# Sample recurrent states updated ahead of the prompt's recurrent blocks instead of behind them

## The chip, the cores and the metric

One core of a Trainium2 chip runs the whole program. The metric is device microseconds of one execution, from its start to its end; less is better.

## The reference, cut to what matters

One inference step of a two-layer decoder trunk for a prompt of 512 tokens and 8 sample sequences of one token each. The first layer mixes attention (over cached latent rows for the samples) with a gated recurrent head group. For each of 4 recurrent heads there is a 128 x 128 state:

```python
o_c = einsum('btha,bhav->bthv', qe_c, S)
S = dec_c[..., None] * S + einsum('btha,bthv->bhav', kd_c, v_c)
...
o = o * rsqrt(mean(o * o) + RMS_EPS) * g_out
return (o * silu(g_raw)), s_fin
```

The prompt runs this over 32 chunks of 16 tokens from a zero state. Each of the 8 samples starts from a state that is read from memory, takes one step, and its new state is an output. The samples' attention reads 32 cached pages for each sample; every page is loaded twice, once laid out for the scores and once for the values.

## The kernel before

The program is written by hand for five engines, with semaphores. All matrix work of the feed-forward parts streams weight units of 512 KB through three buffers; a weight unit is split by ScalarE (`split_hi`) and VectorE (`split_lo`) into a high and a low part before TensorE multiplies by it. `prefetch(n)` on both engines splits unit n + 3.

The change lies between the input projection of the first mixer (`ab_in`, 22 units) and its output projection (`ab_out`). In between the stages are `queries`, `hgrn`, `keys` and `prompts`.

**Sample attention as filler.** The attention of the samples is cut into slots. At named places every engine calls `sample_to(end)` and does its part of all slots up to `end`. TensorE works in slots 3, 7, 11, ... on a score quad (`scores`, L1685: 24 matmuls over 4 jobs, of 2 pages each) and from slot 23 on, every fourth slot, on a value quad (`values`, L1700: 16 matmuls); each sample's softmax begins at its slot 16, 32, and so on. Score pages go into a ring of 8 jobs `s_raw` (SyncE's queue issues the loads), value pages into a ring of 8 jobs `v_raw` (GpSimd's queue three jobs of four, SyncE's the fourth). A job may be loaded again once the quad that last used its place is done, so the rings hold two quads.

**hgrn.** For each of 16 blocks m (4 heads by 4 blocks of 128 tokens): `block_scores` turns keys and values and multiplies them (L1772 to L1774), ScalarE keeps them, VectorE spreads the values (`masked`), `outer` (L1784) makes 8 chunk products, VectorE adds them into a ring of states one behind the other (L1285, 8 for a block), and TensorE forms the block's outputs (L1808, L1814), which ScalarE and VectorE take out (L813, L1264). Slots 0 to 64 are spread over the 16 blocks, 4 to each.

**The sample states, behind the blocks.** VectorE lays the 8 samples' keys and values side by side (`kv_pad`), TensorE turns both (L1823), GpSimd clears `q_bd`, ScalarE copies the keys (L821) and VectorE spreads the values to `v_bd` (L1304). Then in three sets (3, 3 and 2 units, `STATE_SETS`) TensorE makes outer products into banks 0 to 2 (L1843), and VectorE updates the states with them (L1315, 32 updates of 128 x 128). TensorE multiplies the states by the queries (`outputs`, L1833, twice 32 matmuls). GpSimd loads the states and stores them in turn with value pages: two states ahead of the blocks, six behind them, since their memory is that of work buffers of the blocks. Slots 65 to 73 fall in this stage.

**The norm.** ScalarE squares, takes one logarithm (L829) and one exponential (L831) for the samples' outputs and the prompt's together; VectorE scales, TensorE turns back (L1857 the samples', L1860 the prompt's), VectorE gates, ScalarE and VectorE split for the output projection. Slots 74 to 83 fall here. `keys` (from L1876, slots 84 to 95) and `prompts` (prompt attention, the other slots) follow, then `ab_out`.

`sample_queries` (VectorE, behind `masked(1)`) writes the samples' own keys and clears and fills `q_s`, which slot 3 needs.

## Time and profile before

| | us |
|---|---|
| median of 3 runs (lowest, highest) | 2275.16 (2272.53, 2280.35) |
| profiled execution | 2284.63 |
| its span, first to last instruction | 2282.9 |
| TensorE busy | 2185.3 (96 %) |
| VectorE busy | 1036.6 (45 %) |
| ScalarE busy | 730.8 (32 %) |
| GpSimd busy | 120.2 (5 %) |

The page says that TensorE is busy nearly throughout. That mean hides the stretch of the mixer from 550 to 890 us, where the engines alternate and the pages of the cache are moved. Stage by stage one reads that stretch in the windows view (busy time of each engine, granted TensorE clock as a share of full speed, busy share of the DMA engines, GB/s), and then the timelines of single engines. A timeline row is: start, duration, engine, line, operation, tiles, count, and in brackets the idle time before it and what ended it.

### The profile page before, as it was taken

How to read it: one execution, taken by the hardware profiler on the slowest of the kernel's cores; microseconds unless marked ns; L12 is line 12 of the kernel's file. 1: busy time of each engine (PE TensorE's matmuls, PEld its weight loads, DVE VectorE, ACT ScalarE, POOL GpSimd, SP SyncE). 2: the span in 40 equal slices, each digit the busy share in tenths (PEclk: the TensorE clock that was granted, in tenths of full speed). 3: DMA queues.
4: the chain of work that ended last, by engine and by line, in shares of the span. 5: the costliest groups of instructions: out<-in, count | busy, mean ns of one | idle time of the engine just before them, and what ended most of it. 6: DMA issues, size and time to landing. Idle time of an engine off the chain costs nothing.

```text
span 2282.9 us, 46816 instructions
## 1 busy us (share of the span) xinstructions
PE 2185.3 (96%) x18285; PEld 2072.4 (91%) x18285; DVE 1036.6 (45%) x2002; ACT 730.8 (32%) x1292; POOL 120.2 (5%) x226
## 2 busy tenths in 40 slices
PE   8999999998776789999999999999999999999997
PEld 8999999997443458999999999999999999999997
DVE  5444434366654344544433444443446664444333
ACT  6222223354212333422222232222232233222222
POOL 0000000001234241000000000000000000000000
PEclk9999999998887789999999999999999999999999
DMA  4222223234799872222222222222322222222222
GB/s 162 92 92 92 92 102 100 81 125 147 213 265 279 236 212 93 84 92 92 92 92 100 97 91 91 92 92 92 102 92 92 92 93 92 88 87 91 94 100 75
DMA packets 101037, 261.98 MB, mean 115 GB/s; under 512 B 14385, under 2 KB 49218, under 8 KB 100866
## 3 DMA queue, kind: packets, MB, share of 16 engines
q1 hardware_dynamic: 89746, 228.83, 31.6%
q0 software_dynamic: 11184, 31.69, 4.7%
q8 instruction: 72, 1.18, 0.2%
q14 instruction: 35, 0.29, 0.0%
HBM read 255.29 MB, written 5.16 MB: 114 GB/s over the span
## 4 chain that ended last, share of the span: by engine, by line
PE 61%; DVE 1%; ACT 0%; issue 0%; DVEq 0%; ACTq 0%
PE bank L279 20%; PE bank L278 20%; PE bank L280 20%; PE bank L1929 1%; PE bank L1908 0%; PE bank L303 0%; DVE sb_x L1012 0%; PE bank L1921 0%; PE bank L1700 0%; PE bank L1943 0%; DVE sb_x L373 0%; ACT L312 0%; ACT sb_t L343 0%; DVE sb_h_lo L351 0%; ACT sb_h_hi L338 0%
## 5 line engine op out<-in xcount | busy, mean ns | idle before, releaser
L278 PE MATMUL bank<-sb_h_hi,sb_w_hi 128*128 128x260 f32 x3552 | 1005.9, 283 | 9.8 <-DVE sb_h_lo L1471 8.2
L279 PE MATMUL bank<-sb_h_lo,sb_w_hi 128*128 128x260 f32 x3552 | 1007.1, 284 | 0.0
L280 PE MATMUL bank<-sb_h_hi,sb_w_lo 128*128 128x260 f32 x3552 | 1003.8, 283 | 0.0
L250 ACT ACTIVATE sb_w_hi<-sb_raw 128x1024 fp32r<-128x1024 f32 x339 | 359.7, 1061 | 1260.8 <-PE bank L280 1257.1
L278 PEld LDWEIGHTS bank<-sb_h_hi,sb_w_hi 128*128 128x128 f32 x3552 | 668.5, 188 | 11.5 <-DVE sb_w_lo L256 8.3
L280 PEld LDWEIGHTS bank<-sb_h_hi,sb_w_lo 128*128 128x128 f32 x3552 | 671.4, 189 | 0.0
L279 PEld LDWEIGHTS bank<-sb_h_lo,sb_w_hi 128*128 128x128 f32 x3552 | 668.1, 188 | 0.2
L256 DVE TENSOR_TENSOR sb_w_lo<-sb_raw,sb_w_hi 128x1024 fp32r<-128x1024 f32 x339 | 415.3, 1225 | 382.4 <-ACT sb_w_hi L250 381.6
L279 PE MATMUL bank<-sb_a_lo,sb_w_hi 128*128 128x260 f32 x1408 | 399.1, 283 | 0.0
L278 PE MATMUL bank<-sb_a_hi,sb_w_hi 128*128 128x260 f32 x1408 | 398.7, 283 | 0.0
L280 PE MATMUL bank<-sb_a_hi,sb_w_lo 128*128 128x260 f32 x1408 | 397.7, 282 | 0.0
L280 PEld LDWEIGHTS bank<-sb_a_hi,sb_w_lo 128*128 128x128 f32 x1408 | 265.1, 188 | 0.0
L278 PEld LDWEIGHTS bank<-sb_a_hi,sb_w_hi 128*128 128x128 f32 x1408 | 264.9, 188 | 0.0
L279 PEld LDWEIGHTS bank<-sb_a_lo,sb_w_hi 128*128 128x128 f32 x1408 | 264.5, 188 | 0.0
L980 DVE TENSOR_TENSOR sb_t<-bank,sb_t 128x260 f32<-128x260 f32 x176 | 75.3, 429 | 261.1 <-PE bank L280 258.3
L972 DVE TENSOR_TENSOR sb_t<-bank,sb_r 128x260 f32<-128x260 f32 x176 | 74.4, 425 | 221.3 <-PE bank L280 200.7
L466 POOL DMA_DIRECT2D sb_v_raw<-in_cache x192 | 103.8, 541 | 195.0 <-PE bank L1700 176.2
L1685 PE MATMUL bank<-sb_s_raw,sb_q_s 96*32 96x256 f32 x768 | 60.1, 449 | 16.0 <-DMA sb_s_raw<-in_cache 8.8
L278 PE MATMUL bank<-sb_m_hi,sb_w_hi 128*128 128x260 f32 x256 | 73.2, 286 | 0.8 <-DVE sb_m_lo L1454 0.8
L279 PE MATMUL bank<-sb_m_lo,sb_w_hi 128*128 128x260 f32 x256 | 73.2, 286 | 0.0
L280 PE MATMUL bank<-sb_m_hi,sb_w_lo 128*128 128x260 f32 x256 | 73.0, 285 | 0.0
L985 DVE TENSOR_TENSOR sb_a_lo<-sb_t,sb_a_hi 128x260 f32 (+1 forms) x176 | 67.1, 423 | 0.0
(279 smaller groups left out, 1556.3 us busy)
## 6 DMA issues: line engine op xcount, KB each, us to landing
sb_raw<-in_w SPq DMA_DIRECT2D x339, 512.0 KB, 3.5
sb_s_raw<-in_cache SPq DMA_DIRECT2D x256, 144.0 KB, 4.7
sb_v_raw<-in_cache POOLq DMA_DIRECT2D x192, 128.0 KB, 5.3
sb_v_raw<-in_cache SPq DMA_DIRECT2D x64, 128.0 KB, 5.8
sb_x<-in_x SPq DMA_DIRECT2D x4, 520.0 KB, 6.2
out_y<-sb_x SPq DMA_DIRECT2D x8, 260.0 KB, 2.3
sb_st<-in_state POOLq DMA_DIRECT2D x8, 256.0 KB, 8.2
out_state_s<-sb_st POOLq DMA_DIRECT2D x8, 256.0 KB, 5.7
```

The source lines that it names most:

```text
L250: nc.scalar.activation(w_hi[slot][:], raw[slot][:], ACT.Copy).then_inc(S("w_hi_done"), 1)
L256: nc.vector.tensor_tensor(w_lo[slot][:], raw[slot][:], w_hi[slot][:], ALU.subtract).then_inc(S("w_lo_done"), 1)
L278: nc.tensor.matmul(out, wh, xh, start=first and c == 0, stop=False)
L279: nc.tensor.matmul(out, wh, xl, start=False, stop=False)
L280: mm = nc.tensor.matmul(out, wl, xh, start=False, stop=last and c == chunks - 1)
L466: eng.dma_start(slots[k % RING][0:rows, j, :], dram["cache"][bass.ds(page_numbers[j], 1), lo:lo + rows * width].rearrange("a (p w) -> (a p ...
L972: dve.tensor_tensor(t1[:, half[hf]], pair(g, hf), r[:, half[hf]], ALU.mult) \
L980: dve.tensor_tensor(t3[:, half[hf]], pair(g + 1, hf), t2[:, half[hf]], ALU.mult) \
L985: dve.tensor_tensor(a_lo[:, ff, half[hf]], t3[:, half[hf]], a_hi[:, ff, half[hf]], ALU.subtract) \
L1685: last = mm(out, q_s[0:SR, i, c, :], s_raw[(COLG * n + j) % RING][0:SR, :, c * P:(c + 1) * P], start=q % 2 == 0 and c == 0, stop=q % 2 == ...
L1929: last = mm(bank[3][:, b * P:(b + 1) * P], v_t[:, k, vals], prob_t[:, tri(b) + k, :], start=k == 0, stop=k == b)
```

## The change

All 8 states now lie where the value pages' ring lies (`v_raw`), so they can be loaded in front of the blocks, and no value page is loaded until all 8 have been stored. The state stage moves as a whole between `queries` and the blocks; its slots become 1 to 9, the blocks' become 10 to 73. `w_uk` moves to the memory of the block states. The samples' own keys (`own_rows`) and `kv_pad` (`state_rows`) are written during the last two units of `ab_in`; the rest of `sample_queries` comes ahead of the states. The samples' norm and gate run ahead of block 0, with their own logarithm and exponential; the prompt's norm stays behind the blocks with its own. The split of weight unit 95 moves from the last head of `queries` to block 3, and SyncE loads unit 98 behind the cache pages instead of ahead of them. The engines' instructions of the state stage are otherwise the old ones; VectorE gets one copy more (`vs_t`). Not shown below: the removed copies of the moved code, and the matching lines of the other engines.

```diff
@@ -164,13 +164,12 @@
             return at_h + n * TOK
 
         q_t, = tiles_at(R(0), ("q_t", [P, HEADS, NT]))
+        st = tiles_at(R(8), *[(f"st{b}", [P, BH, P]) for b in range(BATCH_D)])
         v_raw = tiles_at(R(8), *[(f"v_raw{i}", [P, JOB, KV_LORA]) for i in range(RING)])
-        w_uk, = tiles_at(R(8) + 4 * JOB * KV_LORA * 4, ("w_uk", [NOPE, HEADS, KV_LORA]))
         assert RING * JOB * KV_LORA * 4 <= 8 * TOK
...
-        kv_pad, ks_t, os_sb = tiles_at(work, ("kv_pad", [P, 2, BH, CG]), ("ks_t", [P, P]), ("os_sb", [P, P]))
+        v_bd, q_bd = tiles_at(at_blk + 2 * BH * P * 4, ("v_bd", [P, BATCH_D, P]), ("q_bd", [P, BH, BATCH_D * CG]))
+        w_uk, = tiles_at(at_blk + 2 * BH * P * 4, ("w_uk", [NOPE, HEADS, KV_LORA]))
+        assert BH * P == CH_ROW * P and BATCH_D * P + BH * BATCH_D * CG == 2 * CH_BLK * P == HEADS * KV_LORA
+        ks_t, vs_t = tiles_at(at_r, ("ks_t", [P, P]), ("vs_t", [P, P]))
@@ -410,14 +408,17 @@
         HALF_B = BATCH_D // 2
 
 
+        def after_state(u):
+            return u + 2
+
         def after_hgrn(m, part):
-            return 4 * m + part + 1
-
-        def after_state(u):
-            return 65 + u + 1
+            return 9 + 4 * m + part + 1
 
         def after_norm(n):
             return 73 + n + 1
+
+        def after_sample_mix(n):
+            return 81 + n + 1
 
@@ -494,6 +495,10 @@
                         sp.wait_ge(S("w_lo_done"), 3 * i + (n_first + k - 2))
                         sp.dma_start(raw[k][:].rearrange("p c m -> p (c m)"), dram["w"][3 * i + (n_first + k)]) \
                             .then_inc(S(f"w_loaded{k}"), 16)
+
+            def load(n):
+                sp.wait_ge(S("w_lo_done"), n - 2)
+                sp.dma_start(raw[n % 3][:].rearrange("p c m -> p (c m)"), dram["w"][n]).then_inc(S(f"w_loaded{n % 3}"), 16)
 
             sp.dma_start(gain[:], dram["gain"]).then_inc(S("gain_loaded"), 16)
@@ -514,7 +519,9 @@
             numbers = page_numbers(sp, 0, COLG)
             for k in range(COLG):
                 load_job(sp, "s", k, numbers[k])
-            stream(n_mid, n_cache)
+            stream(n_mid, n_cache - 3)
+            load(n_cache - 3)
+            load(n_cache - 2)
 
             sp.wait_ge(S("half_done"), 2 * U0["ukv"])
             for k in range(COLG, S_JOBS + LAG):
@@ -523,9 +530,10 @@
                         numbers = page_numbers(sp, k, 4)
                     load_job(sp, "s", k, numbers[k % 4])
                 if k >= LAG and (k - LAG) % 4 == 3:
-                    if k - LAG == RING - 1:
-                        sp.wait_ge(S("q_lat_mm"), 1)
+                    if k - LAG == COLG - 1:
+                        sp.wait_ge(S("st_stored"), 16 * BATCH_D)
                     load_job(sp, "v", k - LAG, page_numbers(sp, k - LAG, 1)[0])
+            load(n_cache - 1)
             stream(n_cache, N_UNITS)
             for hf in range(2):
                 for d in range(0, KC, 2):
@@ -566,31 +574,22 @@
                 pool.memset(att[i][:], 0.0).then_inc(S("att_zeroed"), 1)
             pool.wait_ge(S("half_done"), 2 * U0["uq"])
             pool.dma_start(w_uk[:], dram["w_uk"]).then_inc(S("w_uk_loaded"), 16)
-            pages_to(LAG - 4)
-            pool.wait_ge(S("ckv_stored"), 16)
-            pool.wait_ge(S("q_s_ready"), Q_S_STEPS)
-            state_in(0)
-            state_in(1)
+            for b in range(BATCH_D):
+                state_in(b)
             pool.wait_ge(S("q_lat_mm"), 1)
+            pool.memset(q_bd[:], 0.0).then_inc(S("q_cleared"), 1)
+            pool.wait_ge(S("s_step"), BH * HALF_B)
+            for b in range(HALF_B):
+                pool.dma_start(dram["state_s"][b], st[b][:]).then_inc(S("st_stored"), 16)
+            pool.wait_ge(S("s_step"), BH * BATCH_D)
+            pool.wait_ge(S("os_mm"), 1)
+            for b in range(HALF_B, BATCH_D):
+                pool.dma_start(dram["state_s"][b], st[b][:]).then_inc(S("st_stored"), 16)
+            pool.wait_ge(S("st_stored"), 16 * BATCH_D)
             for m in range(HG):
                 pages_to(after_hgrn(m, 3))
             pool.wait_ge(S("final_kept"), BH)
-            pool.wait_ge(S("o_mm"), HG)
-            state_in(2)
-            state_in(3)
-            pool.memset(q_bd[:], 0.0).then_inc(S("q_cleared"), 1)
-            pool.wait_ge(S("o_squared"), HG)
-            for b in range(HALF_B, BATCH_D):
-                state_in(b)
             pool.dma_start(dram["state_p"], s_fin[:]).then_inc(S("s_fin_stored"), 16)
-            pages_to(after_state(3))
-            pool.wait_ge(S("s_step"), BH * HALF_B)
-            for b in range(HALF_B):
-                pool.dma_start(dram["state_s"][b], st[b][:]).then_inc(S("st_stored"), 16)
-            pages_to(after_state(7))
-            pool.wait_ge(S("s_step"), BH * BATCH_D)
-            for b in range(HALF_B, BATCH_D):
-                pool.dma_start(dram["state_s"][b], st[b][:]).then_inc(S("st_stored"), 16)
             pages_to(SLOTS)
             pool.wait_ge(S("s_done"), BATCH_D * QUADS)
             pool.dma_start(w_uv[:], dram["w_uv"]).then_inc(S("w_uv_loaded"), 16)
@@ -735,8 +734,8 @@
                         if n >= 2:
                             act.wait_ge(S("q_ready"), n - 1)
                         act.activation(t2[NOPE:NOPE + ROPE, half[hf]], t1[NOPE + ROPE:P, half[hf]], ACT.Copy).then_inc(S("q_moved"), 1)
-                    if h in (2, 5, 7):
-                        prefetch(n0 + (2, 5, 7).index(h))
@@ -799,8 +798,26 @@
                     act.activation(ke[:, h, o_block(h, b)], kd[:, h, o_block(h, b)], ACT.Square, accum_out=o_ss[:, m:m + 1]) \
                         .then_inc(S("o_squared"), 1)
 
+                act.wait_ge(S("kv_turned"), 1)
+                act.activation(ks_t[:], O_BANK[:, 0:P], ACT.Copy).then_inc(S("ks_kept"), 1)
+                act.wait_ge(S("q_cleared"), 1)
+                act.activation(q_bd[:, :, 0:BATCH_D * CG:CG + 1], z_q[:, :, SEQ:NT], ACT.Copy).then_inc(S("q_spread"), 1)
+                for u in range(-1, BATCH_D):
+                    sample_to(after_state(u))
+                act.wait_ge(S("os_mm"), 1)
+                act.activation(os_sb[:], bank[3][:, 0:P], ACT.Copy).then_inc(S("os_kept"), 1)
                 keep(0)
                 keep(1)
+                act.wait_ge(S("os_kept"), 1)
+                act.activation(os_sq[:], os_sb[:], ACT.Square, accum_out=o_ss[:, HG:HG + 1]).then_inc(S("os_squared"), 1)
+
+                def norm_factors(cols, n):
+                    act.activation(o_fac[:, cols], o_ss[:, cols], ACT.Ln, bias=cst[:, C_EPS:C_EPS + 1], scale=1.0 / DK).then_inc(S("o_log"), 1)
+                    act.wait_ge(S("o_log"), n)
+                    act.activation(o_fac[:, cols], o_fac[:, cols], ACT.Exp, scale=-0.5).then_inc(S("o_factor"), 1)
+
+                act.wait_ge(S("os_squared"), 1)
+                norm_factors(slice(HG, HG + 1), 1)
                 for m in range(HG):
                     h, b = divmod(m, BLOCKS)
                     if m + 2 < HG:
...
@@ -1104,6 +1111,35 @@
                         dve.wait_ge(S("silus"), 1)
                         dve.tensor_scalar(z_q[:, :, SEQ:NT], z_q[:, :, SEQ:NT], DK ** -0.5, None, ALU.mult).then_inc(S("gates_ready"), 1)
                         dve.scalar_tensor_tensor(qe, qe, DK ** -0.5, lgf[:], op0=ALU.mult, op1=ALU.mult).then_inc(S("gates_ready"), 1)
+                    if u == 20:
+                        own_rows()
+                    if u == 21:
...
+                    dve.memset(kv_pad[:], 0.0).then_inc(S("pad_step"), 1)
+                    dve.wait_ge(S("pad_step"), 1)
+                    dve.tensor_copy(kv_pad[:, 0, :, 0:BATCH_D], k_s[:]).then_inc(S("pad_step"), 1)
+                    dve.tensor_copy(kv_pad[:, 1, :, 0:BATCH_D], z_i[:, :, SEQ:NT]).then_inc(S("pad_step"), 1)
 
                 factor_ready(READS["ab"])
                 for u in range(AB_UNITS):
...
@@ -1254,9 +1279,36 @@
                         dve.wait_ge(S("att_zeroed"), 3)
                     dve.copy_predicated(att[m % 3][:], intra, bank[m % 2][:, 2 * P:3 * P]).then_inc(S("att_masked"), 1)
 
+                dve.wait_ge(S("kv_turned"), 1)
+                dve.tensor_copy(vs_t[:], V_BANK[:, 0:P]).then_inc(S("vs_kept"), 1)
+                sample_queries()
+                dve.wait_ge(S("q_lat_mm"), 1)
+                dve.wait_ge(S("vs_kept"), 1)
+                dve.tensor_tensor(v_bd[:], vs_t[:].unsqueeze(1).to_broadcast([P, BATCH_D, P]),
+                                  cst[:, C_DIAG:C_DIAG + BATCH_D].unsqueeze(2).to_broadcast([P, BATCH_D, P]), ALU.mult).then_inc(S("v_spread"), 1)
+                sample_to(after_state(-1))
+                unit = 0
+                for n, units_of in enumerate(STATE_SETS):
+                    dve.wait_ge(S("kv_mm"), n + 1)
+                    for i, (h, late) in enumerate(units_of):
+                        if h == 0:
+                            dve.wait_ge(S(f"st_loaded{late}"), 16 * HALF_B)
+                        for b in range(late * HALF_B, (late + 1) * HALF_B):
+                            at = (b - late * HALF_B) * P
+                            last = dve.scalar_tensor_tensor(st[b][:, h, :], st[b][:, h, :], f_s[:, h, b:b + 1], bank[i][:, at:at + P],
+                                                            op0=ALU.mult, op1=ALU.add)
+                            last.then_inc(S("s_step"), 1)
+                        sample_to(after_state(unit))
+                        unit += 1
+
                 masked(0)
                 masked(1)
-                sample_queries()
+                dve.wait_ge(S("o_factor"), 1)
+                dve.tensor_scalar(os_sb[:], os_sb[:], o_fac[:, HG:HG + 1], None, ALU.mult).then_inc(S("o_scaled"), 1)
+                dve.wait_ge(S("o_turned_back"), 1)
+                dve.wait_ge(S("q_spread"), 1)
+                dve.scalar_tensor_tensor(z_q[:, :, SEQ:NT], O_BANK[:, 0:P].rearrange("p (h b) -> p h b", h=BH)[:, :, 0:BATCH_D],
+                                         gain[:, G_OUT:G_OUT + 1], z_g[:, :, SEQ:NT], op0=ALU.mult, op1=ALU.mult).then_inc(S("o_step"), 1)
                 def evacuated(m):
 
                     h, b = divmod(m, BLOCKS)
...
@@ -1851,17 +1847,49 @@
                 pe.wait_ge(S("s_step"), BH * BATCH_D)
                 outputs(1)
 
...
+                        outer(m + 1)
+                    else:
+                        pe.wait_ge(S("state_step"), CH_BLK * HG)
+                    sample_to(after_hgrn(m, 1))
+
+                    if m:
+                        pe.wait_ge(S("o_kept"), m)
+                    else:
+                        pe.wait_ge(S("o_step"), 1)
+                    mm(O_BANK[:, 0:2 * P], att[m % 3][:], kdv[m % 3][:, 1:2, :].to_broadcast([P, 2, P]), start=True, stop=False)
+                    for odd in range(2):
+                        for j in range(COLG):
+                            c = 2 * j + odd
+                            if b or c:
+                                cols = slice(b * P + j * CG, b * P + (j + 1) * CG)
...
-                        last = nc.tensor.transpose(O_BANK[:, 0:P], os_sb[:], ident)
-                    else:
-                        for b in range(BLOCKS):
-                            last = nc.tensor.transpose(bank[h][:, b * P:(b + 1) * P], kd[:, h, o_block(h, b)], ident)
+                    for b in range(BLOCKS):
+                        last = nc.tensor.transpose(bank[h][:, b * P:(b + 1) * P], kd[:, h, o_block(h, b)], ident)
                     last.then_inc(S("o_turned_back"), 1)
-                    sample_to(after_norm(1 if h < 0 else 2 + h))
+                    sample_to(after_norm(h))
                 for h in range(BH):
-                    sample_to(after_norm(6 + h))
```

## Rows read from the trace of the kernel before

**Rows 1.** Windows view: length, PE, PEld, DVE, ACT, POOL busy, clock, DMA share, GB/s.
```profile
606.00:681.00 75.00, 57.74 (x648) 32.00 (x650) 41.51 (x131) 15.83 (x54) 29.41 (x55) 0.91 1.06 263
681.00:731.00 50.00, 36.03 (x322) 17.35 (x322) 20.80 (x62) 9.36 (x22) 21.84 (x40) 0.69 0.97 275
...
757.00:889.00 132.00, 110.66 (x918) 74.46 (x919) 58.09 (x173) 47.27 (x127) 42.92 (x79) 0.87 0.70 195
```

**Rows 2.** TensorE's timeline from the state stage to the first key product.
```profile
684.92 0.44 PE L1823 MATMUL bank<-sb_cst,sb_kv_pad 128*128 128x128 f32 x2
691.69 2.08 PE L1843 MATMUL bank<-sb_v_bd,sb_ks_t 32*128 32x512 f32 x6 [6.33 <-ACT sb_ks_t L821]
...
707.45 2.08 PE L1843 MATMUL bank<-sb_v_bd,sb_ks_t 32*128 32x512 f32 x4
709.46 1.94 PE L1833 MATMUL bank<-sb_st,sb_q_bd 128*32 128x128 f32 x32
...
714.03 1.08 PE L1833 MATMUL bank<-sb_st,sb_q_bd 128*32 128x128 f32 x32
719.44 0.47 PE L1857 MATMUL bank<-sb_cst,sb_os_sb 128*128 128x128 f32 x1 [4.33 <-DVE sb_os_sb L1322]
720.03 1.11 PE L1860 MATMUL bank<-sb_cst,sb_kd 128*128 128x128 f32 x4
...
728.62 1.50 PE L1685 MATMUL bank<-sb_s_raw,sb_q_s 96*32 96x256 f32 x24
729.94 1.05 PE L1700 MATMUL bank<-sb_v_raw,sb_p_t 128*32 128x256 f32 x16
730.91 0.50 PE L1876 MATMUL bank<-sb_ckv_hi,sb_w_hi 128*128 128x512 f32 x1
```

**Rows 3.** GpSimd's timeline: the clearing of the query tile.
```profile
690.24 0.97 POOL L581 MEMSET sb_q_bd<- 128x1024 f32 x1
```

**Rows 4.** VectorE's timeline: a split, own keys, first block state, spread, first state updates.
```profile
549.98 1.23 DVE L256 TENSOR_TENSOR sb_w_lo<-sb_raw,sb_w_hi 128x1024 fp32r<-128x1024 f32 x1 [1.24 <-ACT sb_w_hi L250]
...
553.49 1.50 DVE L1149 COPY sb_own_k<-sb_z_mla 32x8 f32<-32x8 f32 x8
...
556.95 0.27 DVE L1282 COPY sb_s_ring<-bank 128x128 f32<-128x128 f32 x1
...
685.39 1.23 DVE L1304 TENSOR_TENSOR sb_v_bd<-bank,sb_cst 128x1024 f32<-128x1024 f32 x1 [4.13 <-PE bank L1823]
...
698.78 3.19 DVE L1315 SCALAR_TENSOR_TENSOR sb_st<-sb_st,sb_f_s,bank 128x128 f32<-128x128 f32 x12 [11.12 <-DMA sb_st<-in_state]
```

**Rows 5.** TensorE's timeline: end of the queries, own scores, value quads 0, 2 and 10.
```profile
549.79 0.33 PE L1772 MATMUL bank<-sb_cst,sb_kd 128*128 128x128 f32 x1
...
566.51 1.35 PE L1669 MATMUL bank<-sb_own_k,sb_q_s 96*8 96x1 f32 x48
...
600.56 1.22 PE L1700 MATMUL bank<-sb_v_raw,sb_p_t 128*32 128x256 f32 x16
...
616.44 1.05 PE L1700 MATMUL bank<-sb_v_raw,sb_p_t 128*32 128x256 f32 x16
...
683.43 1.55 PE L1700 MATMUL bank<-sb_v_raw,sb_p_t 128*32 128x256 f32 x16
```

**Rows 6.** ScalarE's timeline: outputs of blocks 0, 5 and 15; a table load.
```profile
564.35 0.37 ACT L813 ACTIVATE sb_z_q<-bank,sb_cst 128x128 f32<-128x128 f32 x1 [8.37 <-PE bank L1814]
...
599.49 0.37 ACT L813 ACTIVATE sb_z_q<-bank,sb_cst 128x128 f32<-128x128 f32 x1 [5.14 <-PE bank L1814]
...
679.94 0.37 ACT L813 ACTIVATE sb_z_q<-bank,sb_cst 128x128 f32<-128x128 f32 x1 [3.00 <-PE bank L1814]
...
717.21 0.31 ACT L829 ACTIVATE sb_o_fac<-sb_o_ss,sb_cst 128x17 f32<-128x17 f32 x1
717.54 1.28 ACT L831 ACT_TABLE_LOAD   x1
```

**Rows 7.** Waits of TensorE from 606 to 731 us: total, times, longest.
```profile
PE bank L1685 <- DMA sb_s_raw<-in_cache: 2.9, 3, 1.1
```

More of the change, by code:

```diff
@@ L172, in build @@
         z_g, ke = tiles_at(R(24), ("z_g", [P, BH, NT]), ("ke", [P, BH, SEQ]))
-        st4, st5, st6, st7 = tiles_at(R(28), *[(f"st{i}", [P, BH, P]) for i in range(4, BATCH_D)])
         m_hi, m_lo = tiles_at(R(16), ("m_hi", [P, KC, NT], F32R), ("m_lo", [P, KC, NT], F32R))
@@ L193, in build @@
         work = R(36)
-        kdv0, kdv1, kdv2, att0, att1, att2, v_blk0, v_blk1, s_ring, s_fin, st0, st1, self_row, q_s, own_k, o_lat, decay, p_own_c = tiles_at(
+        kdv0, kdv1, kdv2, att0, att1, att2, v_blk0, v_blk1, s_ring, s_fin, kv_pad, os_sb, os_sq, _, self_row, q_s, own_k, o_lat, decay, p_own_c = tiles_at(
             work, *[(f"kdv{i}", [P, 2, P]) for i in range(3)], *[(f"att{i}", [P, P]) for i in range(3)],
             *[(f"v_blk{i}", [P, CH_ROW, P]) for i in range(2)], ("s_ring", [P, 2 * CH_BLK, P]), ("s_fin", [P, BH, P]),
-            *[(f"st{i}", [P, BH, P]) for i in range(2)], ("self_row", [P, CC * P]), ("q_s", [P, BATCH_D, SK, CG]),
+            ("kv_pad", [P, 2, BH, CG]), ("os_sb", [P, P]), ("os_sq", [P, P]), ("unused", [P, BH, P]), ("self_row", [P, CC * P]), ("q_s", [P, BATCH_D, SK, CG]),
             ("own_k", [P, SK, BATCH_D]), ("o_lat", [P, CC, HEADS, BATCH_D]), ("decay", [P, BH, SEQ // CHUNK]),
@@ L1295, in hgrn @@
                 evacuated(HG - 1)
[L1297 to L1322 removed]
+                dve.wait_ge(S("o_factor"), 2)
+                dve.wait_ge(S("o_kept"), HG)
                 for h in range(BH):
@@ L1852, in hgrn @@
                 outputs(1)
-                for h in range(-1, BH):
-                    pe.wait_ge(S("o_scaled"), h + 2)
-                    if h < 0:
-                        last = nc.tensor.transpose(O_BANK[:, 0:P], os_sb[:], ident)
-                    else:
-                        for b in range(BLOCKS):
-                            last = nc.tensor.transpose(bank[h][:, b * P:(b + 1) * P], kd[:, h, o_block(h, b)], ident)
+                block_scores(0)
+                block_scores(1)
@@ new lines, in hgrn @@
+                pe.wait_ge(S("os_kept"), 1)
+                outer(0)
+                pe.wait_ge(S("o_scaled"), 1)
+                nc.tensor.transpose(O_BANK[:, 0:P], os_sb[:], ident).then_inc(S("o_turned_back"), 1)
+                for m in range(HG):
+                    h, b = divmod(m, BLOCKS)
+                    if m + 2 < HG:
+                        block_scores(m + 2)
+                    sample_to(after_hgrn(m, 0))
+                    if m + 1 < HG:
+                        outer(m + 1)
[12 more added lines that the diff above has]
+                                cols = slice(b * P + j * CG, b * P + (j + 1) * CG)
+                                last = mm(O_BANK[CG * j:CG * (j + 1), odd * P:(odd + 1) * P], qe[:, h, cols],
+                                          s_ring[:, (CH_BLK * m + c) % (2 * CH_BLK), :], start=False, stop=odd == 1)
+                    last.then_inc(S("o_mm"), 1)
+                    sample_to(after_hgrn(m, 3))
@@ L1861, in hgrn @@
+                pe.wait_ge(S("kv_kept"), HG)
+                pe.wait_ge(S("att_masked"), HG)
+                for h in range(BH):
+                    pe.wait_ge(S("o_scaled"), h + 2)
+                    for b in range(BLOCKS):
+                        last = nc.tensor.transpose(bank[h][:, b * P:(b + 1) * P], kd[:, h, o_block(h, b)], ident)
                     last.then_inc(S("o_turned_back"), 1)
-                    sample_to(after_norm(1 if h < 0 else 2 + h))
+                    sample_to(after_norm(h))
```

138 lines of the change are left out of this document (41 added, 97 removed).

## Prediction

> **What bounds the kernel now.** I read the page first: TensorE 96 % busy over the span, so outside the mixer nothing is to be had from a change of order. Then the windows by stage, and there the mixer is another program [rows 1]. While the recurrent blocks run with both kinds of pages (606 to 681 us) TensorE is busy 57.74 of 75 us, and the DMA share is 1.06 at 263 GB/s. In the state and norm stage behind them (681 to 731) it is 36.03 of 50 us, the granted clock falls to 0.69 (so about half of the stretch at 1.2 GHz), and the DMA share is 0.97. In the prompt attention (757 to 889) the DMA share is 0.70 and TensorE 84 % busy: from there on the engines' own work decides. So between 606 and 731 us there are two limits close together: the chain of the engines, and the flow of pages. TensorE waits for score pages only 2.9 us there [rows 7], but the share near 1 says that the queues had no pause, so a faster chain would meet them.
>
> Third I read the timelines of the state stage for its idle time. TensorE turns the keys at 684.92 and then idles 6.33 us [rows 2], since the copy of the keys stands on ScalarE behind a wait for GpSimd's clearing of the query tile, done at 690.24 [rows 3] because GpSimd had value pages to issue first. VectorE idles 11.12 us for the last states to land [rows 4]. TensorE idles 4.33 us for the norm's factor [rows 2]. These are what a move can remove, together with the traffic of the states, which lies in the stretch where the pages are pressed.
>
> **The change part by part.** I follow two clocks: when the engines could begin the key products (730.91 now, [rows 2]), and when the pages allow it (value quad 14 runs at 729.94, 1 us ahead of it [rows 2]). The later one counts, and behind the keys the work is the same.
>
> Front, state stage. It starts at 549.79, where block 0 starts now [rows 5]. Turning costs 0.44 [rows 2]; then VectorE makes about five small copies at 0.19 (eight take 1.50) and spreads v_bd in 1.23 [rows 4], so TensorE starts at about 552.6, 2.8 us in. GpSimd's clearing (0.97 [rows 3]) now begins as soon as the latent queries end and lies beside that. The states are issued from about 528, behind the w_uk load, and have over 20 us to land; nothing waits for them unless they take more than that.
> From there two bounds. If TensorE runs at 2.4 GHz, VectorE's updates are the path: 32 of them at 0.27 (12 take 3.19 [rows 4]) are 8.5, plus three outer products ahead (1.6), one between sets (0.5) and the last outputs (1.08 [rows 2]): 11.7, in all 14.5 us. If it runs at 1.2 GHz, TensorE's own queue is the path: 8 products at 1.04 (two take 2.08), outputs twice 1.94, score quads 0 and 1 at about 2.7 (1.50 at full clock, times the 1.8 between the two output rows), own scores about 2.4 (1.35 [rows 5] by the same ratio): 8.3 + 3.9 + 5.4 + 2.4 = 20.0, in all 22.8 us. I take 20.2, nearer the upper end, because the state stage behind ran at 0.69 [rows 1] and this front has the same alternation.
>
> Front, samples' norm. In the old place TensorE ended the outputs at 715.1 and had turned them back at 719.9 [rows 2], 4.8 us. Now ScalarE's two copies for blocks 0 and 1 (about 0.8) come in between, and VectorE's gate (0.2) behind, with 0.4 for hand-overs: 6.2. VectorE waits inside this chain, and block 0's state steps are queued behind that wait. The first state step comes at 549.8 + 20.2 + 6.2 = 576.2 instead of 556.95 [rows 4]: **19.3 us later**.
>
> Blocks. Block 0's output comes 7.4 us behind the first step (564.35). Up to block 5 a block takes 7.0 on the mean (599.49 - 564.35 over 5), from there, with value quads, 8.05 (679.94 - 599.49 over 10) [rows 6]. The slots are now ten ahead, so value quads begin in block 3 and not in block 5. I take 23.2 for blocks 1 to 3 (two light ones at about 6.2, and the one with the first softmax at about 10.8: the five that take 35.1 now hold four light ones and that one), then 12 at 8.05 = 96.6: block 15 is out at 576.2 + 7.4 + 23.2 + 96.6 = 703.4, **23.5 us later** than 679.94. The split of unit 95 adds up to 1.23 on VectorE [rows 4] and about 1.1 on ScalarE in block 3; it leaves the end of the queries, where the block start waited for it. I count 0.6.
>
> Behind the blocks. From block 15's output to the first prompt turn took 40.1 us (679.94 [rows 6] to 720.03 [rows 2]). Now there are a score and a value quad (2.6 us, up to 4.6), and behind them evacuation, square, logarithm, exponential and scaling. The old gap of 4.33 covers that chain from the square on; with evacuation and the wait for the quads I take 8.2, bounds 6 and 10. So the prompt's turns begin at about 711.6 instead of 720.0, and from there to the keys the same two quads and turns take the same 10.9 us. **By the engines the keys come 8.4 us earlier.**
>
> The logarithm and the exponential need a table load each (1.28 [rows 6]). The old chain holds one pair of loads; the new program has two pairs, and each of my two chains holds its own. The Trainium skill ("ScalarE: Activation LUTs", What ACT_TABLE_LOAD costs) gives about 2.66 us for a switch, with a drain. By that each pair would cost 5.3, and the change would lose another 2.7 us on both chains. The rows show the exponential's load starting 0.02 us behind the logarithm's end (717.52 [rows 6]), so I don't take it.
>
> Pages. Value quad 0 runs 1.1 us behind block 5's output now (600.56 [rows 5] against 599.49 [rows 6]); it would be 1.1 behind block 3's, at 606.8 + 1.1 = 607.9. No value page may be issued before all states are stored; with the outputs done at 570 and a few us to land that is about 577, 30 us ahead of the first use. Two quads take 15.9 us (600.56 to 616.44) and the following eight 67.0 (to 683.43), 8.37 each [rows 5], with DMA at its limit. Quad 14 is then at 607.9 + 15.9 + 12 x 8.37 = 724.2, plus about 1 us for the prompt state's 256 KB: 725.2, against 729.94. **By the pages 4.7 us earlier**: 7.3 lost at quad 0, 12 won by the 4.2 MB of states that no longer lie among the pages.
>
> The pages are later by 3.7, so they decide; with the 0.6 for the split, rounded, the gain is **4.5 us**.
>
> Counted at nothing. The own keys (about 3 us of VectorE) and kv_pad (0.8) move to the last units of the projection, where VectorE has idle time (45 % busy over the whole span); if that cover is short, the drains of the queries shift by up to 0.8. SyncE's unit 98 is issued behind the pages, about 40 us ahead of its use; its cost would be one late unit, some 4 us, if the pages ran to the end of the prompt stage. State loads in the queries' window: beside weights that are loaded units ahead.
>
> **The rivals.**
> First, the pages don't set the pace. Then the engines' clock counts: 8.4 less the 0.6, near 8 us, and up to 14 if the front runs at 2.4 GHz. For it: TensorE waits for score pages only 2.9 us in 125 [rows 7]. Against it: the share of 1.06 [rows 1]. By the Trainium skill ("DMA: Bandwidth & Descriptors", Specifications) the engines reach 435 GB/s, and the memory's share of a core is 358; at such rates a quad would take 5 to 6 us and the pages would never decide. The trace shows 263 [rows 1] where the queues have no pause.
>
> Second, slower: the state stage costs in front what it cost behind. It held TensorE from 684.92 to 715.1, 30 us, 10 more than I allow; in front there is no value work to fill the hand-overs, TensorE may stay at 1.2 GHz into the first blocks, and while it lasts both rings stand full or empty and DMA carries nothing. Quad 0 would be at 618, quad 14 at 735: 5 us slower. The point from which it loses is a front of 25 us; from 32 the loss is over what a measurement can tell. For it: granted clock 0.69 [rows 1]. Against it: the two long waits inside the 30 us have their causes removed.
>
> Third, the gain is swallowed: the prompt attention paces itself by slots and shares DMA with the same pages; if its pages are late there (share 0.70, so not on the mean [rows 1]), the end stays where it is: 0 to 2 us.
>
> **How the numbers follow.** The profiled execution took 2284.63 us with a span of 2282.9, 9.5 above the median of 2275.16. The sum of differences holds for both: 2284.63 - 4.5 = 2280.1 by the profile, 2275.16 - 4.5 = 2270.7 by the median, which I predict. About 0.3 % (6.8 us) is what a measurement of this kernel can tell from no change. Chances: the forecast 0.45 (2267 to 2275), the engines' pace 0.28 (2261 to 2268), slower 0.14 (2276 to 2284), swallowed 0.13 (2273 to 2276). The range from 2260 to 2280 leaves out a little at both ends. Faster by over 0.3 % (below 2268.3) is nearly all of the engines' case and a sixth of the forecast's: 0.35. Slower by over 0.3 % (above 2282) is most of the bad part of the second rival: 0.11. Within: 0.54.
>
> **What would show it.** In the profile after: no wait of VectorE for states; the last outputs at about 570, first block state at about 576; value quad 0 at about 608 and quad 14 at about 725; the gap ahead of the prompt's turns some 4 to 6 us with the quads ahead of it; first key product at about 726. If value quads still follow each other at 8.4 with the DMA share over 1, the pages decide. A front of over 25 us, or quad 14 later than 730, makes the prediction wrong.

## The result and the profile after

| | before | after |
|---|---|---|
| median (lowest, highest), 4 runs each, us | 2275.52 (2272.53, 2280.35) | 2296.63 (2294.80, 2298.29) |
| ratio of after to before, 95 % interval | | 1.0091 (1.0071 to 1.0110) |
| profiled execution, its span, us | 2284.63, 2282.9 | 2297.29, 2295.6 |

The change made the kernel 21 us slower. I had forecast 4.5 us faster, so even the sign was wrong. In the profiled executions the span grew by 12.7 us only, because the one of before lay 9.1 us above its median and the one of after 0.7 above its own; the ratio above is from the runs.

The windows view of after, by stage: the state stage and norm in front, and the blocks with value pages up to the first key product (length, then busy time of PE, PEld, DVE, ACT, POOL with counts, granted clock, DMA share, GB/s).

```profile
549.00:575.00 26.00, 20.35 (x200) 10.77 (x200) 14.37 (x48) 4.93 (x11) 5.23 (x9) 0.66 0.60 190
...
606.00:746.00 140.00, 98.80 (x970) 51.52 (x966) 61.69 (x187) 28.52 (x83) 44.47 (x83) 0.82 0.79 216
```

The second row answers the first of [rows 1]. Before, in the blocks with value pages, the DMA engines had no pause (share 1.06, 263 GB/s). Now they have (0.79, 216 GB/s), and TensorE is busy for 71 % of the stretch instead of 77 %. So neither the pages nor TensorE's work limits this stage any more; something between the engines does.

TensorE's timeline of after, at the points that the prediction named (start, duration, engine, line, operation, tiles, count, in brackets the idle time before it and what ended it):

```profile
549.30 0.44 PE L1819 MATMUL bank<-sb_cst,sb_kv_pad 128*128 128x128 f32 x2
552.32 2.08 PE L1839 MATMUL bank<-sb_v_bd,sb_ks_t 32*128 32x512 f32 x6 [2.58 <-DVE sb_v_bd L1287]
...
567.88 1.05 PE L1829 MATMUL bank<-sb_st,sb_q_bd 128*32 128x128 f32 x32
...
606.78 1.05 PE L1725 MATMUL bank<-sb_v_raw,sb_p_t 128*32 128x256 f32 x16
...
736.90 2.79 PE L1887 MATMUL bank<-sb_cst,sb_kd 128*128 128x128 f32 x12 [4.91 <-DVE sb_kd L1355]
...
745.64 1.05 PE L1725 MATMUL bank<-sb_v_raw,sb_p_t 128*32 128x256 f32 x16
746.62 0.50 PE L1904 MATMUL bank<-sb_ckv_hi,sb_w_hi 128*128 128x512 f32 x1
```

VectorE's timeline of after, the first block state:

```profile
574.79 0.28 DVE L1334 COPY sb_s_ring<-bank 128x128 f32<-128x128 f32 x1
```

ScalarE's timeline of after, the output of block 15 and the factors behind it:

```profile
727.74 0.37 ACT L832 ACTIVATE sb_z_q<-bank,sb_cst 128x128 f32<-128x128 f32 x1 [5.95 <-PE bank L1877]
...
732.90 1.28 ACT L815 ACT_TABLE_LOAD   x1
734.20 0.31 ACT L815 ACTIVATE sb_o_fac<-sb_o_ss,sb_cst 128x16 f32<-128x16 f32 x1
734.52 1.28 ACT L817 ACT_TABLE_LOAD   x1
```

| | predicted | measured |
|---|---|---|
| samples' outputs done | 570.0 | 568.9 |
| first block state | 576.2 | 574.8 |
| value quad 0 | 607.9 | 606.8 |
| from value quad to value quad, mean of 14 | 8.38 | 9.92 |
| output of block 15 | 703.4 | 727.7 |
| from that output to the prompt's turns | 8.2 | 9.2 |
| value quad 14 | 725.2 | 745.6 |
| first key product | 726 | 746.6 |

(The means are (725.2 - 607.9) / 14 and (745.64 - 606.78) / 14.) Up to value quad 0 every step came within 1.5 us, and so did the tail. All of the miss lies between quad 0 and block 15: the 12 blocks with value quads take 10.2 us each ((727.74 - 605.73) / 12, from the output of block 3 to that of block 15) and not 8.05.

What the engines wait for there: the waits view (us in total, times, longest) over the blocks with value quads, first of before, 606 to 680 us.

```profile
PE bank L1784 <- DVE sb_s_ring L1285: 8.8, 6, 1.8
DVE sb_weight L1208 <- PE bank L1736: 8.0, 3, 2.9
...
DVE sb_mx_h L1168 <- PE bank L1685: 2.6, 3, 1.8
...
DVE sb_p_t L1191 <- PE bank L1721: 1.4, 2, 1.1
```

The same view of after, 606 to 728 us (L1809, L1193, L1233 and L1216 are the same four lines).

```profile
PE bank L1809 <- DVE sb_s_ring L1337: 31.2, 11, 3.6
...
DVE sb_mx_h L1193 <- PE bank L1710: 21.3, 6, 4.6
DVE sb_weight L1233 <- PE bank L1761: 15.5, 3, 5.7
DVE sb_p_t L1216 <- PE bank L1746: 12.8, 3, 4.5
```

VectorE waits 49.6 us for TensorE at three places of the softmax (12.0 before), and TensorE waits 31.2 us for VectorE's block states (8.8 before). The stretch of after holds 12 blocks and that of before 10; for one block it is 4.1 against 1.2 us, and 2.6 against 0.9. In this stretch of after the view lists no wait of TensorE for pages. They wait for each other in turn. Pieces of the timelines show how. VectorE before:

```profile
644.93 0.28 DVE L1282 COPY sb_s_ring<-bank 128x128 f32<-128x128 f32 x1
645.25 1.11 DVE L1285 SCALAR_TENSOR_TENSOR sb_s_ring<-sb_s_ring,sb_decay,bank 128x128 f32<-128x128 f32 x3
...
649.36 0.69 DVE L1168 TENSOR_REDUCE sb_mx_h<-bank 128x1 f32<-128x512 f32 x1 [1.81 <-PE bank L1685]
...
650.41 1.56 DVE L1285 SCALAR_TENSOR_TENSOR sb_s_ring<-sb_s_ring,sb_decay,bank 128x128 f32<-128x128 f32 x4
```

TensorE before, beside it:

```profile
646.51 2.79 PE L1685 MATMUL bank<-sb_s_raw,sb_q_s 96*32 96x256 f32 x24
...
652.12 1.13 PE L1784 MATMUL bank<-sb_v_blk,sb_kdv 64*128 64x512 f32 x4 [0.81 <-DVE sb_s_ring L1285]
```

VectorE after:

```profile
668.13 0.69 DVE L1193 TENSOR_REDUCE sb_mx_h<-bank 128x1 f32<-128x512 f32 x1 [4.55 <-PE bank L1710]
...
669.19 1.50 DVE L1337 SCALAR_TENSOR_TENSOR sb_s_ring<-sb_s_ring,sb_decay,bank 128x128 f32<-128x128 f32 x4
...
670.86 1.56 DVE L1337 SCALAR_TENSOR_TENSOR sb_s_ring<-sb_s_ring,sb_decay,bank 128x128 f32<-128x128 f32 x4
```

TensorE after, beside it:

```profile
662.84 1.94 PE L1809 MATMUL bank<-sb_v_blk,sb_kdv 64*128 64x512 f32 x4 [2.57 <-DVE sb_s_ring L1337]
...
666.58 1.47 PE L1710 MATMUL bank<-sb_s_raw,sb_q_s 96*32 96x256 f32 x24
...
672.56 1.43 PE L1809 MATMUL bank<-sb_v_blk,sb_kdv 64*128 64x512 f32 x4 [3.06 <-DVE sb_s_ring L1337]
```

Before, VectorE makes the first four states of a block (644.93 to 646.4) **before** TensorE begins the score quad (646.51), then takes the quad's maximum (649.36), then makes the other four. After, the maximum (668.13) stands **in front of all eight**: the products that the states need are done at 664.8 (662.84 + 1.94), but VectorE idles 4.55 us for the quad, only then makes the states, and TensorE idles 3.06 us for them before the next block's products (672.56).

The code says why. VectorE calls `sample_to` at four places of a block: behind four states (part 0), behind eight (part 1), behind the next spread (part 2) and at the block's end (part 3). TensorE's quads are slots 3, 7, 11, ..., and what VectorE needs from them stands in slots 0, 8 and 12 of each 16 (the two maxima and the reciprocal), the turned probabilities in slot 5. Before, block m did slots 4m to 4m + 3, so slots 0, 8 and 12 were part 0 of a block. Now it does 9 + 4m to 12 + 4m. Nine is one more than a multiple of four: slots 0, 8 and 12 have become part 3, right behind TensorE's quad of the same block (three blocks of four have one of them), and slot 5 has moved from part 1 to part 0. TensorE's own quads stay at the end of its block either way. I call this theory **A**, the slots' places (A1 where VectorE's alone are meant). My rival **B** was that what is new in the program makes the blocks slow (the front's state traffic, TensorE's clock behind it, the later pages), whatever the slots' numbers. Where an expectation names a theory, it is one of these.

### The profile page after: what moved, and what is told of

It is laid out like the page before. It is cut to its first block, busy times and chain, and to the rows that moved or that the text cites. A ratio compares the mean times of both kernels' runs of the same rounds, so it can differ in the third digit from the quotient of the medians.

```text
span 2295.6 us, 46814 instructions
## 1 busy us (share of the span) xinstructions
PE 2188.1 (95%) x18285; PEld 2072.1 (90%) x18285; DVE 1035.4 (45%) x2003; ACT 733.3 (32%) x1295; POOL 120.0 (5%) x226
## 3 DMA queue, kind: packets, MB, share of 16 engines
q1 hardware_dynamic: 89746, 228.83, 31.2%
q8 instruction: 72, 1.18, 0.2%
## 4 chain that ended last, share of the span: by engine, by line
PE 61%; DVE 1%; ACT 0%; issue 0%; DVEq 0%; ACTq 0%
PE bank L277 20%; PE bank L276 20%; PE bank L278 20%; PE bank L1957 1%; PE bank L1936 0%; PE bank L301 0%; DVE sb_x L1019 0%; PE bank L1949 0%; PE bank L1725 0%; PE bank L1971 0%; DVE sb_x L371 0%; ACT L310 0%; ACT sb_t L341 0%; DVE sb_h_lo L349 0%; ACT sb_h_hi L336 0%
```

## Experiments

In every run below the kernel before ran on the same chip beside it, and its median there lay between 2277 and 2280 us (2275.5 in the result above); the ratios are to that, so kernels of different runs are better compared by their ratios than by their medians. Waits are those of the blocks with value quads.

**Slots aligned.** The change with eight slots in front instead of nine.

```diff
         def after_state(u):
-            return u + 2
+            return u + 1
 
         def after_hgrn(m, part):
-            return 9 + 4 * m + part + 1
+            return 8 + 4 * m + part + 1
```

> The changed kernel with all its engines' slots in the state stage and the blocks one earlier: the state stage ends with slot 7 and the blocks begin at slot 8, so each block again holds slots 0, 1, 2, 3 modulo 4 at the same four places as in the kernel before. Nothing else differs. Theory A (the blocks are slow because the slots stand one place off within a block): blocks with value quads fall from 10.0 to 8.0 to 8.4 us, 12 of them give back 19 to 24 us, the total is 2268 to 2277. Theory B (the blocks are slow for what the move itself did: the value ring filled late, a second pair of table loads, other memory, weight unit 95 split in block 3): blocks stay at 10 us and the total at 2294 to 2299.

Measured: 2273.79 us, ratio 0.9978 (0.9963 to 0.9994). The waits view, 606 to 702 us:

```profile
PE bank L1809 <- DVE sb_s_ring L1337: 13.8, 9, 1.8
...
DVE sb_weight L1233 <- PE bank L1761: 7.0, 3, 2.7
PE bank L1710 <- DMA sb_s_raw<-in_cache: 6.2, 8, 2.0
DVE sb_p_t L1216 <- PE bank L1746: 4.5, 3, 1.8
DVE sb_mx_h L1193 <- PE bank L1710: 4.3, 3, 2.5
```

TensorE's timeline, value quad 14 and the first key product:

```profile
723.95 1.93 PE L1725 MATMUL bank<-sb_v_raw,sb_p_t 128*32 128x256 f32 x16
725.82 0.80 PE L1904 MATMUL bank<-sb_ckv_hi,sb_w_hi 128*128 128x512 f32 x1
```

One slot less takes the three waits of VectorE from 49.6 to 15.8 us, and the loss is gone. What is left stands where the prediction put it: block 15 out at 701.2 (703.4 predicted), quad 14 at 724.0 (725.2), keys at 725.8 (726). The 12 blocks behind block 3 take 8.0 us each ((701.25 - 605.02) / 12; 8.05 predicted). TensorE now waits 6.2 us for score pages in the blocks and 8.9 more between them and the keys, as it would at a flow that the pages decide. B expected a slow kernel here, and falls.

**The kernel before, one slot on.** Nothing of the change but the phase of the slots.

```diff
         def after_hgrn(m, part):
-            return 4 * m + part + 1
+            return 1 + 4 * m + part + 1
```

> The kernel before with the blocks' slots one further on all engines (block m ends its places at slots 4m+1, 4m+2, 4m+3, 4m+4 past the first instead of one less); no work is moved otherwise. Theory A: its 10 blocks with value quads go from 8.05 to about 10 us, and the ones before them lose some too: 2292 to 2303. Theory B: within 3 us of 2275.5.

Measured: 2300.53 us, ratio 1.0100 (1.0068 to 1.0132). The waits view, 606 to 707 us:

```profile
PE bank L1784 <- DVE sb_s_ring L1285: 25.6, 9, 3.5
DVE sb_mx_h L1168 <- PE bank L1685: 19.5, 5, 4.5
DVE sb_weight L1208 <- PE bank L1736: 18.2, 3, 6.6
...
DVE sb_p_t L1191 <- PE bank L1721: 7.9, 2, 3.9
```

The same waits appear in the old kernel, with no state moved, at the price of the whole change. So one slot makes the loss both ways.

**Which engine.** The slots are renumbered on all engines. These two move them on VectorE alone: in the change one slot back, in the kernel before one slot on (at all four places; one is shown).

```diff
-                            sample_to(after_hgrn(m, 0))
+                            sample_to(after_hgrn(m, 0) - 1)
```

> The changed kernel, with the slots in the blocks one back on VectorE alone; TensorE and ScalarE keep theirs. Theory A1 (what hurts is VectorE's queue: slots 0 and 5 modulo 16 and the like stand in front of its state steps and wait there for TensorE's quad): as in the run with all slots aligned, 2268 to 2278, idle time of VectorE ahead of mx_h and weight in the blocks from 21.3 and 15.5 us to under 12 each. Theory A2 (it is TensorE's or ScalarE's order): 2290 to 2299. Theory B: 2294 to 2299.

Measured: 2273.07 us, ratio 0.9969 (0.9954 to 0.9984). The waits view, 606 to 703 us:

```profile
DVE sb_p_t L1216 <- PE bank L1746: 14.6, 3, 8.4
PE bank L1809 <- DVE sb_s_ring L1337: 12.2, 9, 2.0
...
DVE sb_mx_h L1193 <- PE bank L1710: 4.7, 5, 2.1
```

VectorE's order alone gives the aligned kernel's time. The turned probabilities still cost one long wait (8.4 us, in one block of 15.9 us). TensorE itself waits 2.24 us for score pages in that block and then takes 2.79 us for the quad (1.47 in the next one). That the rest comes from TensorE's and ScalarE's slots, which stand where the change put them, no run here shows.

```diff
-                            sample_to(after_hgrn(m, 0))
+                            sample_to(after_hgrn(m, 0) + 1)
```

> The kernel before, with the blocks' slots one further on VectorE alone. Theory A1: slower by about as much as with all engines one further, 2290 to 2303. Theory A2: 2273 to 2280. Theory B: 2273 to 2278.

Measured: 2312.55 us, ratio 1.0142 (1.0113 to 1.0170), above what I expected. The waits view, 606 to 715 us:

```profile
PE bank L1784 <- DVE sb_s_ring L1285: 30.6, 10, 3.5
...
DVE sb_mx_row L1195 <- PE bank L1727: 12.1, 3, 4.0
```

The sign is as A says. The size isn't: a fourth wait (the row of maxima, L1195, 12.1 us against 1.1 before) comes in. The code offers a reason that no run here takes apart: VectorE runs a slot ahead of the other engines here, which it doesn't in the change.

**Which of VectorE's places.** Two halves of the cause, each taken from the change alone. First only the last place of a block is moved on (slots 0, 8 and 12 then come behind four states of the next block, as slot 5 does already):

```diff
-                    sample_to(after_hgrn(m, 3))
+                    if m == HG - 1:
+                        sample_to(after_hgrn(m, 3))
```

> The changed kernel, in which VectorE alone leaves out the slots' last place of a block (but for block 15): what stood there, the slots 0 modulo 4, comes after the first four state steps of the next block. The place of slot 5 modulo 16 stays where the change put it. If the slots 0 modulo 4 are the main harm (VectorE idles 24.2 us ahead of mx_h and 15.5 ahead of weight in the changed kernel's blocks, against 3.6 and 8.0 before): 2276 to 2284. If slot 5 modulo 16 is (16.2 us ahead of p_t): 2288 to 2296. Theory B, which nothing speaks for any more: 2296.

Measured: 2274.36 us, ratio 0.9978 (0.9963 to 0.9993). The waits view, 606 to 703 us:

```profile
DVE sb_p_t L1216 <- PE bank L1747: 15.3, 3, 6.3
...
DVE sb_mx_h L1193 <- PE bank L1711: 4.7, 5, 1.5
```

The total is a little under the 2276 to 2284 us that I had set for this place being the main harm.

Then only the first place is moved back (slot 5 comes behind eight states again, slots 0, 8 and 12 stay at the end):

```diff
-                            sample_to(after_hgrn(m, 0))
+                            sample_to(after_hgrn(m, 0) - 1)
```

> The other half: the changed kernel, in which VectorE alone does the slots 1 modulo 4 (with them slot 5 modulo 16, the copy to p_t) after all eight state steps instead of after four. The slots 0 modulo 4 stay in front of the steps. If those are the main harm: 2288 to 2295. If slot 5 modulo 16 is: 2274 to 2284.

Measured: 2283.26 us, ratio 1.0019 (1.0004 to 1.0035). That misses the 2288 to 2295 us that I had set for the last place being the main harm, and lies inside the 2274 to 2284 set for the first place being it. The waits view, 606 to 710 us:

```profile
DVE sb_mx_h L1193 <- PE bank L1710: 15.9, 5, 4.5
...
DVE sb_p_t L1216 <- PE bank L1746: 5.1, 2, 2.7
```

The last place gives back the whole loss (2296.6 to 2274.4), and the first place alone gives back 13 us of it, though its own wait shrinks by 8 us only. The two don't add up: 22 and 13 against 22 together, or by the ratios 26 and 16 against 26. So each place alone does much of the harm. Either the pages hide what is left of the one once the other is gone, or the wait for the probabilities is worth little by itself.

**Do the pages set the pace?** In three kernels the value pages from the ring's second round on are cut to half.

```diff
-            rows, lo, width = (SR, 0, S_W) if kind == "s" else (PAGE, SR * S_W, KV_LORA)
+            rows, lo, width = (SR, 0, S_W) if kind == "s" else (PAGE if k < RING else PAGE // 2, SR * S_W, KV_LORA)
```

In the aligned kernel:

> The run with all slots aligned, from which half of the bytes of the value pages are left out from job 8 on (only 64 of 128 partitions are loaded, the others keep old rows); all instructions stay, the sample rows of the output are not the reference's. If the pages decide when the keys begin (725.8 us in the aligned run), value quads come at 7.0 to 7.8 us instead of 8.4, the keys at 717 to 723, TensorE's waits for score pages go, and the total is 2262 to 2270. If the engines' chain decides: value quads as before, keys at 725 to 727, total 2271 to 2276.

Measured: 2262.94 us, ratio 0.9924 (0.9901 to 0.9948). Value quads come every 7.56 us ((710.0 - 604.2) / 14) instead of 8.42 ((724.0 - 606.1) / 14), and the keys at 711.0, earlier than the 717 to 723 that I expected. TensorE's waits for score pages up to the keys shrink from 15.1 us to 0.8. The windows view, 640 to 700 us, first of the aligned kernel with whole pages, then of this one:

```profile
640.00:700.00 60.00, 45.12 (x490) 24.04 (x491) 31.23 (x98) 12.23 (x40) 22.27 (x42) 0.91 1.08 261
...
640.00:700.00 60.00, 46.41 (x547) 25.70 (x540) 32.85 (x102) 16.07 (x47) 24.07 (x47) 0.91 1.08 221
```

In the change itself:

> The changed kernel with nothing but the value pages cut to 64 of 128 partitions from the ring's second round on (the samples' outputs are then not the reference's). If the slots' places on VectorE pace the blocks and the pages do not, the light pages give next to nothing there: value quads still about 10 us apart, quad 14 at 742 to 746 us, first key product at 743 to 747, total 2291 to 2297 us, against 2262.9 for the aligned kernel with the same light pages. If the flow of pages has a part in the 10 us, quad 14 comes before 738 us and the total falls below 2288 us.

Measured: 2293.9 us, ratio 1.0071 (1.0048 to 1.0095). Quad 14 is at 746.0 and the keys at 747.0, as in the change with whole pages. The windows view, same stretch:

```profile
640.00:700.00 60.00, 43.30 (x402) 22.44 (x404) 27.34 (x84) 10.62 (x34) 17.20 (x34) 0.80 0.70 166
```

Lighter pages are worth 11 us in the aligned kernel (its ratio falls by 0.0054, 12 us) and 3 to 5 us in the change (2296.6 to 2293.9, or 0.0020 by the ratio, with intervals that overlap), none of them before the keys. So in the change the slots set the pace and the pages do not; once the slots are right, the pages do. That is the limit that the prediction had found, hidden here by another in front of it.

In the kernel with the last place moved:

> Value pages from the ring's second round on load 64 of 128 partitions, as in the aligned kernel with half values (2262.9 us); the samples' outputs are then not the reference's. VectorE has its slots of the blocks' last place moved, as in the run with that edit alone (2274.4 us); its wait for the turned probabilities (18.7 us there) stays. If the pages' pace was what hid that wait, then it shows once the pages are lighter: two waits of about 4 us on the chain, 2266 to 2273 us, so clearly later than 2262.9. If that wait costs nothing by itself (TensorE reaches the next state products late for another reason), the kernel comes to the aligned one with half values: 2261 to 2265 us.

Measured: 2265.22 us, ratio 0.9943 (0.9926 to 0.9961). The waits view, 606 to 700 us:

```profile
DVE sb_p_t L1216 <- PE bank L1747: 11.8, 3, 3.9
```

The total lies between the two ranges that I had set. The keys come at 716.0: 5.5 us earlier than with whole pages (721.5), 5.0 later than in the aligned kernel with the same half pages. The blocks with slot 5, one in four, take 10.1 to 12.2 us there, the others 6.4 to 7.5. So the trace says that the wait does cost about 5 us where the pages are light. With whole pages it shows no cost: there the keys came 4.3 us earlier than in the aligned kernel (721.5 against 725.8). These are single traces, and the runs of one kernel spread by 3 to 16 us; by the total the two kernels' intervals overlap, and how much of the missing sum of 13 us (16 by the ratios) the wait explains stays open.

**More slots in front.** Twelve slots (again a multiple of four) beside the state stage, so that value quads begin a block earlier.

```diff
         def after_state(u):
-            return u + 2
+            return (4, 5, 6, 8, 9, 10, 12, 12, 12)[u + 1]
 
         def after_hgrn(m, part):
-            return 9 + 4 * m + part + 1
+            return 12 + 4 * m + part + 1
```

> The changed kernel with twelve slots in the state stage instead of nine (three score quads, the first of them while TensorE would wait for v_bd), the blocks' slots from 12 on, so again with 0, 1, 2, 3 modulo 4 at the places of the kernel before; the norm's slots follow at 76. Value quads then begin in block 2 instead of block 3. If the pages decide behind quad 0, everything behind comes earlier by a block less the score quad in front, 3 to 5 us against the aligned run: quad 0 at 598 to 602, keys at 719 to 723, total 2266 to 2272. If the engines' chain decides: 2272 to 2277. Where the front grows by more than it saves: over 2277.

Measured: 2273.26 us, ratio 0.9973 (0.9960 to 0.9987). TensorE's timeline, value quad 0:

```profile
606.26 1.24 PE L1725 MATMUL bank<-sb_v_raw,sb_p_t 128*32 128x256 f32 x16
```

It comes no earlier than in the aligned kernel (606.1), since the third score quad in front puts the first block state off to 580.2 (577.6 there). The total lies in the range that I had set for the engines deciding, but the premise, an earlier quad 0, failed, so this run doesn't test that. The phase is right and the time is the aligned kernel's; the gain that I had hoped for from an earlier start of the pages isn't there.

The aligned kernel and the two like it (VectorE one slot back, twelve slots) lie at 0.9969 to 0.9978 and can't be told apart. They beat both kernels, by 0.2 to 0.3 % the one before and by 1.1 to 1.2 % the change as made.

## Why the prediction was wrong

**The step that failed** is the block period: "Up to block 5 a block takes 7.0 on the mean ..., from there, with value quads, 8.05" and then "12 at 8.05 = 96.6". It took the period of [rows 6] over to the new program as a property of a block's work. It is one of the order on VectorE: with every slot one place on, the blocks with value quads take 10.2 us, so 12 of them 122.0 instead of 96.6. That is 25.4 us, and block 15 was 24.3 late, with block 3 out 1.1 early. With it fell the next step, "The pages are later by 3.7, so they decide": the engines' clock came out about 20 us behind the one forecast for the pages. I saw that the numbers moved ("The slots are now ten ahead, so value quads begin in block 3 and not in block 5"), used it for where quad 0 falls, which was right, and didn't divide by four.

**What the profile of before could have told.** Its timeline shows the maximum at 649.36 between two lots of four states, and TensorE's products 2.8 us behind it. Move it ahead of the first lot, and the four states (0.28 + 1.11) that stood ahead of the quad come behind it: 1.4 us more in each block that has such a slot. Three blocks of four have one, so 9 of the 12, about 13 us. This estimate, made afterwards, is half of the 25 us measured (it leaves out slot 5 and the clock; in after the products come 4.4 us behind the maximum, 668.13 to 672.56), but it would have been a rival for the side of slower, with a named place and price. The one that I gave for that side (a front of over 25 us) was another mechanism, and didn't happen: the front took 549.3 to 568.9, 19.6 us.

**What was right.** The front: 20.2 predicted, 19.6 measured, as TensorE alternated between its two clock levels there (granted clock 0.66). The samples' norm: 6.2 against 5.9 (568.9 to 574.8). The waits removed: VectorE's 11.12 us for states [rows 4] and TensorE's 6.33 us for the keys [rows 2] have no match in after; 2.58 us, for the spread values, stand ahead of the first products. The tail: 9.2 us, with a gap of 4.91 for the prompt's factor (4 to 6 predicted). There the two table loads take 1.28 each and the second begins 0.01 us behind the logarithm (734.20 + 0.31); the 2.66 us that the Trainium skill gives for a switch ("ScalarE: Activation LUTs", What ACT_TABLE_LOAD costs) isn't seen here either. And **the pages do decide**, as argued from [rows 1], but only in the aligned kernel; there the forecast's own points hold within 2.2 us; its ratio of 0.9978 lies beside the forecast's 0.9980 (2270.7 / 2275.16). Even there 8.05 was not a block's work alone: with half pages the blocks take 7.6 ((694.30 - 603.17) / 12).

**Slips in the working.** 4.7 less the 0.6 for the split is 4.1, not 4.5. A granted clock of 0.69 means about three fifths of the stretch at 1.2 GHz, not half. And two of the states' loads lay in the first blocks already (issued at 557.64), ahead of the pressed stretch, so 3.7 MB left it, not 4.2. None of the three bears on the miss.

**The first rival** (pages don't set the pace) is refuted in the aligned kernel by the half pages. In the change as made the pages did not set the pace, but because the engines were slower, and not faster as this rival has it. **The third** (gain swallowed in the prompt attention) had little in it: from the first key product to the output projection 154.8 us (746.6 to 901.4) against 157.6 (730.9 to 888.5).

**The account.** The keys come 15.7 us later than before (746.62 against 730.91 [rows 2]); 2.8 us come back in the prompt attention; that is the 12.7 us by which the spans differ (with 0.2 behind). The 21 us of the medians are 8 more, because the profiled execution of before was a long one. Part of the slower blocks is TensorE's clock: in the blocks with value quads the four products at L1809 took 1.13 to 2.08 us (seven of eleven over 1.7) where they took 1.13 to 1.18 before, and from 640 to 700 us the granted clock was 0.83 against 0.91 in the aligned kernel. It came and went with the slots' places: 0.89 with VectorE alone one slot back, 0.81 in the kernel before with its slots one on. No run here holds its share apart from that of the waits.

## What to carry to other kernels

Where filler work is dealt out in numbered slots to fixed places of a loop, its numbers may be moved only by a multiple of the loop's slots, or every engine's queue has to be read anew: an engine that works in order and waits at the wrong end of its block costs twice, once for itself and once for the engine that waits for what is queued behind. A period read from a trace belongs to that order; before it is taken over, look at what stands between its instructions and ask whether the change leaves it there. And a limit that is found right (here the pages) says nothing of a new one that the change puts in front of it.

## What the hardware showed

Half the value pages' bytes didn't make the DMA engines idle: in the aligned kernel their share stayed at 1.08 while the rate fell from 261 to 221 GB/s, and quads came 10 % faster (7.56 against 8.42 us). A quad's bytes fell by a quarter (estimated as rate times spacing: 2.20 to 1.67 MB). So at this point the engines spent their time on more than bytes; on what, no run here shows. The Trainium skill ("DMA: Bandwidth & Descriptors", Specifications) gives 435 GB/s as the ceiling of the fabric; the rows shown here reach 275 at most [rows 1].
